# Seven products for eight, narrower attention windows and a norm that is scaled later

### What does this kernel compute?

```python
# layer 0: attention of each token of a 16 x 64 grid to a window of 8 rows and 16 columns around it
h = x @ w_in
q, k, v, q_mem = split(h)
s = q k^T * scale + rpb            # masked outside the window
o = softmax(s) v
...
# layers 0 and 1: experts, and a norm behind them
x = layer_norm(ALPHA * x + mixed @ w_out, g0, b0)
x = layer_norm(ALPHA * x + moe(x), g1, b1)      # (u - mean) * rsqrt(var + eps) * g1 + b1
...
# layer 2: gated delta rule, its inputs
h = x @ w_in                       # q, k, v rows, gates of 16 columns, output gate
qkv = silu(conv5(h)); q, k = l2_normalize(q), l2_normalize(k)
# layer 3: hyena, its inputs
h = x @ w_in                       # 4096 columns; 3072 of them go through conv3
```

### What was edited?

Five things change. The attention's step becomes a block of 4 grid rows by 16 columns against 8 or 12 grid rows of 32 columns, 256 or 384 keys, with tables of bias and mask for such blocks and turned values copied to match. The projections of the delta and the hyena inputs go by pairs of weight tiles: each pair is a product of 2 x 2 blocks, made by seven block products where eight were, with sums of weights on GpSimd, sums of x on VectorE, copies of partial results on ScalarE and last sums on VectorE. In the norm behind the experts, ScalarE scales and shifts xT while it copies it out of PSUM, and GpSimd scales and shifts x_tm in the next stage; x is loaded back during the experts. The experts' first weights are loaded in another order. The delta inputs' small gates are multiplied with the weights as the stationary side, and the reciprocals of their norms go through DRAM in another layout.

```diff
+class PairProducts:
+    P1, P2, P4, P5, P6, P3, P7 = range(7)
...
+    def banks(self, u):
+        return ((0, 1, 2, 3), (1, 3, 2, 0), (3, 0, 2, 1))[u % 3]
...
+    def multiply(self, pe, i):
+        u, second = divmod(i, 2)
...
+        def product(bank, a, b, first, last):
+            for k in range(KH):
+                mm = pe.matmul(self.acc[0:n, bank, :], a[:, k, 0:n], b[:, k, :], start=(first and k == 0), stop=(last and k == KH - 1),
+                               skip_group_check=True)
+            mm.then_inc(self.products, 1)
+        if not second:
+            pe.wait_ge(self.w_loaded[u % 2], 32 * (u // 2 + 1))
+            pe.wait_ge(self.combined, max(4 * u - 3, 0))
+            product(X, w[:, lo, 0, :], x[:, lo, 0:BANK], True, True)
+            pe.wait_ge(self.combined, max(4 * u - 2, 0))
+            product(Y, w[:, hi, 0, :], x[:, hi, 0:BANK], True, True)
+            pe.wait_ge(self.combined, max(4 * u - 1, 0))
+            pe.wait_ge(self.x_sums, 3)
+            product(V, w[:, hi, 1, :], self.T[:, 3], True, True)
+        else:
+            pe.wait_ge(self.combined, 4 * u)
+            pe.wait_ge(self.sums_ready, u + 1)
+            pe.wait_ge(self.x_sums, 4)
+            product(W, self.S[:, 0], self.T[:, 0], True, True)
+            pe.wait_ge(self.parts, 4 * u + 1)
+            product(X, self.S[:, 1], self.T[:, 1], False, True)
+            pe.wait_ge(self.parts, 4 * u + 2)
+            product(W, self.S[:, 3], x[:, hi, BANK:2 * BANK], False, True)
+            pe.wait_ge(self.parts, 4 * u + 3)
+            product(X, self.S[:, 2], self.T[:, 2], False, True)
+    def keep_part(self, act, u, j):
...
+        act.activation(self.part[0:n, j, :], self.acc[0:n, (X, W, X, X)[j], :], ACT.Copy).then_inc(self.parts, 1)
+    def combine_w(self, pool, u):
...
+        pool.wait_ge(self.w_loaded[u % 2], 32 * (u // 2 + 1))
+        if u:
+            pool.wait_ge(self.products, 7 * u)
+        link(pool.tensor_tensor(S[0], a(lo, 1), a(hi, 1), ALU.add))
+        pool.tensor_tensor(S[2], a(lo, 0), a(lo, 1), ALU.subtract)
+        link(pool.tensor_tensor(S[1], S[0], a(lo, 0), ALU.subtract))
+        pool.tensor_tensor(S[3], a(hi, 0), S[1], ALU.subtract).then_inc(self.sums_ready, 1)
+    def combine(self, dve, u, j, out):
...
+        dve.tensor_tensor(out, self.acc[0:n, (Y, W, V, X)[j], :], self.part[0:n, (0, 2, 3, 1)[j], :], ALU.add).then_inc(self.combined, 1)
 def neighbourhood_attention(...):
-    R = T // GW
+    QR, QC_, KC, KR = 4, 16, 32, 12
+    GROUPS, BLOCKS = T // (GW * QR), GW // QC_
+    R = GROUPS * BLOCKS
...
+        return g, b, first, KR if inner else WH, 1 if inner else 0, QR if g == 0 else 0
...
-                    sp.dma_start(vo[0:GW], ve[GW:P, 0:NT - 1, :]).then_inc(vo_loaded[j % 2], 16)
-                    sp.dma_start(vo[GW:P], ve[0:GW, 1:NT, :]).then_inc(vo_loaded[j % 2], 16)
+                    for b in range(BLOCKS):
+                        for r in range(QR):
+                            at = r % 2 * GW + COLUMN[b]
+                            sp.dma_start(vt[r * KC:(r + 1) * KC, b], ve[at:at + KC, r // 2]).then_inc(vo_loaded[j % 2], 16)
...
-                        mm = pe.matmul(sp_[r, g % 2, :], qs[j % 2][r, n * GW:(n + 1) * GW], ks[j % 2][r, c0:c0 + WH * GW], start=True, stop=True)
+                        mm = pe.matmul(sp_[r, g % 2, 0:rows * KC], q, k, start=True, stop=True)
...
-                    for i in range(4):
+                    for i in range(window(g % R)[3] // QR):
                         tr = pe.transpose(tp[:, g % 2, i, :], e[:, g % 2, i * P:(i + 1) * P], ident[:])
...
-                    dve.tensor_tensor(bv, bv, mk[:].rearrange("p (a k) -> p a k", a=1).to_broadcast([P, ND, GW]), ALU.add).then_inc(biased, 1)
+                    link(dve.tensor_tensor(bv[:, :, 1, :], bv[:, :, 0, :], mk[:, :, 1, :], ALU.add))
+                    dve.tensor_tensor(bv[:, :, 0, :], bv[:, :, 0, :], mk[:, :, 0, :], ALU.add).then_inc(biased, 1)
+class LateGains:
...
+    def apply(self, pool, n):
+        x = self.x_tm[:, n, :]
+        pool.wait_ge(self.loaded, 48)
+        pool.tensor_tensor(x, x, self.wide[:, 0, :], ALU.mult).then_inc(self.scaled, 1)
+        pool.wait_ge(self.scaled, n + 1)
+        pool.tensor_tensor(x, x, self.wide[:, 1, :], ALU.add)
 def add_and_norm(...):
...
-                    dve.wait_ge(x_loaded[n], 16)
+                    dve.wait_ge(*x_there)
...
-                    link(dve.tensor_tensor(x_tm[:, n, :], x_tm[:, n, :], gb[:, 0, :], ALU.mult))
-                    dve.tensor_tensor(x_tm[:, n, :], x_tm[:, n, :], gb[:, 1, :], ALU.add).then_inc(normed, 1)
...
-                        act.activation(xT[:, :, (n - 2) * P:(n - 1) * P], tp[:, n % 2], ACT.Copy).then_inc(kept, 1)
+                        for k in range(KD):
+                            row = act.activation(xT[:, k, (n - 3) * P:(n - 2) * P], tp[:, (n - 3) % 2, k, :], ACT.Identity,
+                                                 bias=gains.rows[:, 1, k:k + 1], scale=gains.rows[:, 0, k:k + 1])
 def route(...):
-                early.load(sp, [sp.value_load(expert[0:1, b * NL:b * NL + 1], min_val=0, max_val=E - 1) for b in range(STREAMS)])
+                for b in range(STREAMS):
+                    early.load_gate(sp, b, begin[b])
+                for b in range(STREAMS // 2):
+                    early.load_up(sp, b, begin[b])
 def expert_blocks(...):
-                load(wd, w_down, down_loaded, begin, None)
-                even = coming(0, None, 0)
-                next_in(0, None, 0, even)
+                even = coming(0, None, 0)
+                sp.wait_ge(gathered, 16)
+                for b in range(STREAMS // 2, STREAMS):
+                    early.load_up(sp, b, begin[b])
+                next_in(0, None, 0, even)
+                load(wd, w_down, down_loaded, begin, None)
...
+                sp.wait_ge(gates, 2 * TURNS)
+                early.load_x(sp, x_rows)
 def delta_inputs(...):
-        rows = Products(s, xT, tiles)
+        rows = PairProducts(s, xT, tiles)
...
-                    for n in range(NC):
-                        for k in range(KD):
-                            for d in range(2):
-                                mm = pe.matmul(abp[d * CK:(d + 1) * CK, n], xT[:, k, n * CK:(n + 1) * CK], wab[:, k, :, d, :],
-                                               start=(k == 0), stop=(k == KD - 1))
+                    for q in range(T // BANK):
+                        half = slice(q * BANK, (q + 1) * BANK)
+                        for k in range(KD):
+                            part = slice(k % 4 * QUARTER, (k % 4 + 1) * QUARTER)
+                            mm = pe.matmul(sp_[part, half], wab[:, k, :], xT[:, k, half], start=(k < 4), stop=(k >= KD - 4))
 def hyena_inputs(...):
-        rows = Products(s, xT, [w_v[i] for i in range(N)])
+        rows = PairProducts(s, xT, [w_v[i] for i in range(N)])
```

More of the change, by code:

```diff
@@ L412, in neighbourhood_attention @@
     DH, GW, WH = 64, 64, 8
-    R = T // GW
+    QR, QC_, KC, KR = 4, 16, 32, 12
+    GROUPS, BLOCKS = T // (GW * QR), GW // QC_
+    R = GROUPS * BLOCKS
+    KEYS = KR * KC
+    COLUMN = [min(max(b * QC_ - WIN_W // 2, 0), GW - KC) for b in range(BLOCKS)]
     W = out_rows.shape[0]
@@ L481, in _ @@
                     load_w(i)
-                for h in range(2):
-                    sp.dma_start(mk[h * GW:(h + 1) * GW, :], mask).then_inc(mask_loaded, 16)
+                sp.dma_start(mk[:], mask).then_inc(mask_loaded, 16)
                 load_bias(0)
@@ L545, in mix @@
                     for h in range(2):
[L546 to L549, removed]
+                        for i in range(rows // QR):
+                            mm = pe.matmul(op[h * DH:(h + 1) * DH, buf, 0:GW], vts[j % 2][:, b, first // QR + i, h * DH:(h + 1) * DH],
+                                           pt[:, buf, i, h * GW:(h + 1) * GW], start=(i == 0), stop=(i == rows // QR - 1))
                     mm.then_inc(outs, 1)
@@ L572, in keep_projection @@
                     out = place(i)
[L573 removed]
+                    if i < 3 * PAIRS and i % 3 == 0:
+                        by_block = out.rearrange("p (g b a c) -> p g a b c", g=GROUPS, b=BLOCKS, a=QR)
+                        in_rows = acc[:].rearrange("p (g a b c) -> p g a b c", g=GROUPS, b=BLOCKS, a=QR)
+                        for g in range(GROUPS):
+                            last = act.activation(by_block[:, g], in_rows[:, g], ACT.Copy)
+                        last.then_inc(projected, 1)
+                    else:
+                        act.activation(out.rearrange("p n q -> p (n q)") if i % 3 == 2 else out, acc[:], ACT.Copy).then_inc(projected, 1)
                 def keep(g):
@@ L621, in _ @@
                     b = g % 2
-                    c0 = (first_row[n] - n + WH - 1) * GW
+                    _, block, _, rows, table, skipped = window(n)
+                    live = slice(0, rows * KC)
                     if n == 0:
@@ L826, in add_and_norm @@
```

(109 more changed lines are left out.)

404 lines of the change are left out of this document (257 added, 147 removed).

### What did one profiled run look like?

How to read it: one execution, slowest core, us unless ns; L and a number is a source line. 1 busy time by engine, 2 the same in 40 slices (tenths; PEclk the granted TensorE clock), 3 DMA queues, 4 the chain that set the end, 5 groups by cost and what they waited for, 6 DMA issues and landing times. The chain is left out here.

```text
span 6243.2 us, 99428 instructions
## 1 busy us (share of the span) xinstructions
PE 5230.3 (84%) x41825; PEld 2772.8 (44%) x41825; DVE 2227.5 (36%) x3636; ACT 1176.0 (19%) x1965; POOL 288.8 (5%) x300
## 2 busy tenths in 40 slices
PE   7999848995997673899599989999499998967788
PEld 4554422233357531232244459999344443322243
DVE  2333430003206643000471755666432320433331
ACT  1222200001212220010231322222211112412111
POOL 0000000001010000000100000000000000211100
PEclk9999969996998786999798999999799999988899
DMA  3101156663235526674321242322501222568721
GB/s 114 40 21 33 71 213 250 228 231 118 62 104 144 153 87 253 223 270 178 112 85 51 101 138 62 74 63 63 203 27 31 70 72 98 194 238 281 242 79 53
DMA packets 551386, 800.73 MB, mean 128 GB/s; under 512 B 171048, under 2 KB 302504, under 8 KB 550504
## 3 DMA queue, kind: packets, MB, share of 16 engines
q1 hardware_dynamic: 487080, 628.59, 30.4%
q0 software_dynamic: 26240, 95.43, 4.4%
q10 hardware_dynamic: 37696, 71.31, 3.1%
HBM read 1360.29 MB, written 199.75 MB: 250 GB/s over the span
## 5 line engine op out<-in xcount | busy, mean ns | idle before, releaser
L158 PE MATMUL hi_acc<-xT,hi_w 128*128 128x512 f32 x1024 | 446.3, 595 | 6.9 <-DMA hi_w<-in_odd_w_in 6.9
L158 PEld LDWEIGHTS hi_acc<-xT,hi_w 128*128 128x128 f32 x1024 | 193.8, 191 | 243.4 <-issue 236.0
L158 PE MATMUL ri_acc<-xT,ri_w 128*128 128x512 f32 (+1 forms) x576 | 254.8, 601 | 10.1 <-DMA ri_w<-in_even_w_in 10.1
L510 PE MATMUL na_acc<-xT,na_w 128*128 128x512 f32 x448 | 219.3, 637 | 40.6 <-DMA na_w<-in_na_w_in 34.6
L158 PE MATMUL di_acc<-xT,di_w 128*128 128x512 f32 x512 | 226.8, 602 | 7.8 <-DMA di_w<-in_even_w_in 7.8
L732 PE MATMUL op_acc<-op_w,op_m 128*128 128x512 f32 x512 | 224.6, 594 | 0.0
L158 PE MATMUL mi_acc<-xT,mi_w 128*96 128x512 f32 (+1 forms) x512 | 224.2, 598 | 0.0
L3925 PE MATMUL le_gp<-le_g,xT 128*128 128x512 f32 x512 | 220.9, 592 | 0.0
L627 DVE SCALAR_TENSOR_TENSOR na_e<-na_s,na_bs 128x512 f32<-128x512 f32 x96 | 66.4, 692 | 361.2 <-PE na_t L534 309.0
L158 PEld LDWEIGHTS ri_acc<-xT,ri_w 128*128 128x128 f32 (+1 forms) x576 | 109.1, 191 | 155.5 <-issue 145.3
L1276 PE MATMUL moe1e_u_ps<-moe1w_wu,moe1e_xb 128*32 128x512 f32 x1280 | 146.2, 610 | 24.0 <-DMA moe1w_wu<-in_exp_w_up 15.2
(11 more groups left out here) (694 smaller groups left out, 9054.4 us busy)
## 6 DMA issues: line engine op xcount, KB each, us to landing
x_tm<-in_exp_w_gate SPq DMA_DIRECT2D x80, 2048.0 KB
xT<-in_exp_w_gate SPq DMA_DIRECT2D x80, 2048.0 KB
moe0w_wu<-in_exp_w_up SPq DMA_DIRECT2D x80, 2048.0 KB
moe0e_wd<-in_exp_w_down SPq DMA_DIRECT2D x80, 2048.0 KB
moe1w_wu<-in_exp_w_up SPq DMA_DIRECT2D x80, 2048.0 KB
moe1e_wd<-in_exp_w_down SPq DMA_DIRECT2D x80, 2048.0 KB
scratch_rk_f<-ri_out POOLq DMA_DIRECT2D x8, 2048.0 KB, 7.0
sc_rx<-scratch_rk_f SPq DMA_DIRECT2D x32, 512.0 KB, 5.4
```

What stands on the lines that cost most here:

```text
L158: mm = pe.matmul(self.acc[i % 2][0:n, h * BANK:(h + 1) * BANK], self.wbuf[i % 3][:, k, 0:n], self.rhs[:, k, h * BANK:(h + 1) * BANK], star ...
L510: mm = pe.matmul(acc[:, h * BANK:(h + 1) * BANK], wt[:, u, :], xT[:, u, h * BANK:(h + 1) * BANK], start=(u == 0), stop=(u == KD - 1))
```

### What were the times without the change?

| what | value |
|---|---|
| median of 3 runs | 6253.41 us (6244.82 to 6260.09) |
| profiled execution | 6245.01 us, span 6243.2 us |
| PE busy | 5230.3 us (84%) |
| DVE busy | 2227.5 us (36%) |
| ACT busy | 1176.0 us (19%) |
| POOL busy | 288.8 us (5%) |
| mean granted TensorE clock | 0.908 |

### Did it help?

New time over old: 0.9839, so faster.

The changed kernel takes 6152.77 us (median of 4 runs, 6149.72 to 6155.28) against 6254.4 us; the ratio is 0.9839, with a 95% interval of 0.9822 to 0.9856. That is 101.6 us less, half of the 207 us that were forecast, and above the range. The profiled execution took 6153.16 us, with a span of 6151.4 us, 91.8 us less than the one of before.

| stretch, by first records | before, us | after, us | change, us |
|---|---|---|---|
| start to first score | 95.5 | 96.2 | +0.7 |
| attention, first to last score | 544.7 | 534.8 | -9.9 |
| last score to the experts' first product, layer 0 | 269.4 | 256.4 | -13.0 |
| experts' first product to the norm's first gather | 526.8 | 547.0 | +20.2 |
| first gather to the next layer's first rows | 105.7 | 90.6 | -15.1 |

The account below looks back on a forecast made before the run. TensorE was taken as the bound in four of five places, VectorE in the norm behind the experts. Attention 85, norms 36, pair products 80 and expert loads 6 sum to 207 us, giving 6045 us, range 5980 to 6120.

Parts of the forecast that it names:

- Attention, 85 us forecast: Attention: smaller scores, transposes and value products save some 95 us, transfers may give 10 back; 85 us taken.
- some 95 were reckoned: Attention: TensorE's work falls by three eighths, about 1.0 us in each of 96 steps, some 95 us.
- the term for the transfers: Attention: more and smaller transfers for the turned values and a new table may give 10 us back.
- TensorE bounds the narrower step: Attention: VectorE's passes shrink too, so TensorE stays the bound with 320 keys on average instead of 512.
- Hyena inputs, 55 us forecast: Hyena input projections: seven pair products instead of eight save an eighth of over 468 us, about 55 us.
- Delta inputs, 28 us forecast for the products and 14 for the gates: Delta input projections: seven products for eight save about 28 us, regrouped gates about 14 more.
- a share of 17 for hold-ups: Delta and hyena inputs: sums on GpSimd and VectorE, and copies between dependent products, may hold TensorE; 17 us back.
- runs off the path: GpSimd's gains, moved out of the norm behind the experts, were said to run off the path; no cost given.
- Norms, 36 us forecast: Norms behind the experts: VectorE loses two passes of 9.4 and 9.8 us; 18 us in each of two, 36 together.
- x, there earlier: Norms behind the experts: x is there earlier, counted within the 18 us for each norm.
- Expert loads, 6 us forecast net of the barriers: Experts: loads in another order worth perhaps 10 us for both layers; two more barriers cost about 4.
- The strongest way to the other side: Pair products: GpSimd's four sums make TensorE wait 10 us in each of 24 units; about 6286 us; slower 0.03.

### Why was the prediction right in direction and wrong in size?

The direction was right, and the sum was twice too large: 207 us were forecast, 101.6 measured. The main cause is in the attention: sixteen small copies stand ahead of the weights in one transfer queue, and asking for the weights first, with only the order of that queue altered, brings the changed kernel from 6152.8 to 6060.5 us, 92 us less.

- **Attention, 85 us forecast, 10 measured.** That the products shrink was right: scores, transposes and value products fell from 252.7 to 178.2 us by the rows, by about 81 us when records missing from the trace of before are scaled in, where some 95 were reckoned. By the scaled rows the value products shrank by the full three eighths; a score product shrank only from 615 to 455 ns on average, by a quarter. The step that failed is the term for the transfers: more and smaller copies "may give 10 us back". Sixteen copies per pair of heads instead of two take 11.2 us to issue, they wait for the value projection, and the next pair's weights stand behind them in the same queue. TensorE's wait for weights rose from 34.6 to 90.5 us, and the granted clock of the attention fell from 0.97 to 0.91. With the weights asked for ahead of the copies one wait of 8.1 us is left, and the granted clock is 0.98. With 14 of the 16 copies left out in the old place for four of the six pairs, the wait was 54.3 us. So the copies cost what their number takes to issue, about 0.7 us each, and they cost it because urgent loads stand behind them. That TensorE bounds the narrower step holds once the weights are there: its wait for the softmax is 17.9 us with and without the new order. In the old kernel too some 26 of the 34.6 us of waits stood behind copies; with the new order these go as well, and the attention ends 101.7 us earlier than before the change, more than was forecast.
- **Hyena inputs, 55 us forecast, 54.9 measured.** Seven products for eight paid in full here. VectorE's convolution passes are slow here as well, 1869 ns, but TensorE waited for none of them.

```profile
L3573 DVE SCALAR_TENSOR_TENSOR hi_c<-hi_x,hi_cw,hi_c 128x1024 f32<-128x1024 f32 x48 | 89.7, 1869 | 1.7
```

- **Delta inputs, 28 us forecast for the products and 14 for the gates, less a share of 17 for hold-ups in both stages of pair products: 2.1 measured.** The products shrank by 18 us and the gates by 18. The steps that failed are that GpSimd's scaling of x "runs off the path", priced at nothing, and the size of the hold-ups. GpSimd's passes slowed VectorE's convolution from 1285 to 1835 ns a pass; each tile needs four such passes and most tiles a normalization, ScalarE waits for a late VectorE before it copies the next partial product, and TensorE waits for the copy. Without GpSimd's arithmetic in the stage it took 247.1 us instead of 278.2, and the pass 1285 ns; without the scaling alone 259.7 us and 1506 ns. So the work moved out of the norm cost about 18 us one stage later, as much as the norm before that stage had won in its additions, 48.4 to 32.0 us.
- **Norms, 36 us forecast, 12 measured** from the experts' last gate product to the next stage's first rows, 8.0 in layer 0 and 3.9 in layer 1. The norm's own additions took 16.6 us less, near the 18 forecast for each. What failed is that x, there earlier, was priced as free: its load ran beside the experts' last stores, which took 19.1 us to issue instead of 10.0, and the first gather came 7 us later behind the last gate product. With x loaded at the norm, as before the change, the stores took 10.1 us, but the additions 36.3, and the kernel 6150.1 us, the same. From the same points the norms then gain 15.7 us: of the 36 us most were not to be had with either place of the load, and why is in part open.
- **Expert loads, 6 us forecast net of the barriers, 7 measured** to the last gate product, in layer 0 from the attention's last score and in layer 1 from the output projection; four variants with the same loads gave 4.5 to 6.8 us. In layer 0 the new order moved waits about: 1.5 us for gate weights instead of 16.2, but 19.1 for up weights instead of 10.6 and 16.7 for down weights instead of 4.3. That the bytes are the limit there is likely, but no run with the old order in the changed kernel shows it.
- **Unforecast, 9.5 us gained.** The stage of the two scans, which the diff does not touch, took 669.4 us from the first to the last start of its main products and 678.9 before, and 667.2 to 672.0 in the six variants. The cause stays open.

The strongest way to the other side, GpSimd's sums stopping TensorE in every unit, did not come: no wait of TensorE for GpSimd stands in the rows of either stage. GpSimd hurt by another way, through VectorE.

### What carries over to other kernels?

Price a transfer by what stands behind it in its queue, too: an urgent load behind a group that waits for a late producer waits with it. Work moved to an idle engine is free only when it slows no engine that the bottleneck waits for; look at the mean time of the neighbours' instructions, not only at the waits. The same seven products for eight may pay in full in one stage and hardly in another: here 54.9 us in the hyena inputs, where TensorE waited for no other engine, and 2.1 us, regrouped gates included, in the delta inputs, where it came to wait for VectorE and ScalarE.

### What did the runs show of the hardware?

That VectorE slows beside GpSimd was not expected, nor by how much. In the delta inputs a VectorE pass with two operands in SBUF took 1835 ns on average instead of 1285 (128x1024), and again 1285 with GpSimd's arithmetic left out; the plain scaling of 128x1024, which reads one such operand, went from 753 to 1598 ns and back to 753. An addition with one operand in PSUM and one in SBUF, 128x512, took 682 ns with GpSimd busy and 685 with it quiet. The Trainium skill, "SBUF — State Buffer", section "Who interferes with whom", says that VectorE and GpSimd share a pair of ports, that a VectorE instruction with two SBUF inputs contends with a GpSimd instruction that reads SBUF and that one with at most one such input outside the two-port modes does not; the rows of the passes with two operands in SBUF, and of the addition from PSUM, agree with that. In which mode the plain scaling ran, no row shows. Of the two-port modes the page also says that the engine that comes second blocks for the whole of the other's instruction; the means here cannot show that. GpSimd's own sums of 128x512 took from 1377 ns on average, for one of the four in the hyena inputs, to 2002 ns, for another of the four in the delta inputs.

A copy of 64 KB within SBUF took about 0.7 us of the queue's issue, 11.23 us for 16 of them; the two copies of the kernel before, of 224 KB each, took 0.47 and 0.60 us. In these rows the issue goes by the number of the copies and not by their bytes.
